# Residual tiles and three query-key groups turned by DMA transposes, low parts as pieces of their own

## The chip, the cores and the metric

The program runs on one core of one Trainium2 chip. The metric is the device time of one execution, in microseconds (us), the median of several runs.

## The reference

Two stacks on one sequence of 256 tokens with 2048 features, float32 throughout. The first has two layers, the second four, and each layer is a wide matrix product in, a mixer, and a matrix product back onto the residual `x`:

```python
def hybrid_layer(x, ...):                       # twice
    p = rms_norm(x, norm_g) @ w_in
    qk, v, o, z_a, ig, fg, xb, z_b = jnp.split(p, SPLIT_AT, axis=-1)
    qk = jax.nn.silu(causal_dwconv(qk, qk_conv))      # 4 taps along the sequence
    h = mlstm_chunkwise(q, k, v, i_pre, log_f)        # then gate, normalise per head
    xc = causal_dwconv(xb, lru_conv_w) + lru_conv_b
    y_b = rg_lru(xc, ...) * jax.nn.silu(z_b)
    return x + jnp.concatenate([y_a, y_b], axis=-1) @ w_out

def second_block(x, mem, ...):                  # four layers, kinds A B C A
    z = rms_norm_2(x, norm_g[i]) @ w_in
    mix_out = gmlp_spatial_gating | forgetting_attention | differential_attention
    mem_out = memory_attention(mq, mk, mv)
    x = x + jnp.concatenate([mix_out, mem_out], axis=-1) * jax.nn.silu(gate) @ w_out[i]
```

## The kernel before, in words

All matrix products run in **blocks**. A block is two tiles of 128 rows by 512 columns of a weight matrix, 512 KB; eight blocks make a chunk (2048 rows by 512 columns), and there are 1104 blocks. Each float32 operand is split into a rounded high part and a low part, and a product is three TensorE matmuls: high by high (L1697), low by high (L1698), high by low (L1699). Two row groups of tokens, two tiles and three products make 12 matmuls a block.

The order of all work is written out by hand as numbered **slots**, one block to a slot, with small **pieces** hung on slots (`pl.piece(slot, kind, ...)` in `make_plan`). Every engine walks through the same slots in order, and in each slot does its own share of the block and then of the pieces:

- SyncE (SP) issues the load of the slot's block (L751). It waits first for `lo_done` of the block four earlier (`b - RING`, a ring of four). A piece `turn` issues a DMA transpose of 1024 columns of float32, taken as 2048 columns of 16 bits (L756).
- ScalarE (ACT) makes the high part of the block three ahead (`LEAD = 3`, `split`, L933), VectorE (DVE) the low part (L1249) when ACT's is done. ACT waits for `mm_done` of the block that held the buffer before, so it can't start before TensorE has begun the slot. Then both run their pieces.
- TensorE (PE) runs the block once its low part is there (`lo_done`), then its pieces.

The activations that enter a product have features on the partitions, so results (tokens on the partitions) have to be turned. There are two ways:

- `tp`: eight TensorE transposes of 128 by 128 into the banks `TR` (L1784), then high parts on ACT (L1028, L1030) and low parts on DVE. `qt` is the same for the attention's queries and keys; `ct` is the same for the convolution's input (L1766), which ACT copies into `XP` (L1088).
- `xbar`: a piece `apart` on ACT writes the 16-bit halves of the tile apart into a buffer of `APART` (L992); a piece `turn`, `ISSUE = 8` slots on in SP's walk, issues the transpose; a piece `join`, `JOIN = 5` slots on, lets ACT put the halves together again (L999), write the high part into `u` or `y` (L1008 to L1013) and DVE, in the same slot, the low part (L1325 or a scalar_tensor_tensor). In the kernel before only 18 output tiles of mixers (`o` into `y`) go this way.

The places that the prediction steps through:

- **The end of a layer** (five of them carry a next layer's input: both layers of the first stack, layers 0 to 2 of the second). With `h0` the slot where the last 32 blocks of `w_out` begin, the four residual tiles are complete after slots h0+14, +16, +24 and +32. In that slot DVE adds the product to `X` (`ox`, L1555), ACT squares it (`sq`, L974); one slot later is `tp` of that tile (`x0` to `x3`) into `u`. The next layer's first block is in slot h0+32, and takes x0 in its first two blocks, x1 in the next two, and so on.
- **The query-key part** of a first-stack layer: four chunks. With h the slot after a chunk: `cq` copies it to `XT` on ACT in slot h (L1078), `ct` in h+1, the convolution on DVE in h+2 (taps 3 and 2) and h+3 (taps 1 and 0), `cqs` in h+4: tanh on ACT, one multiplication on DVE into `QKB`. After the fourth come the gates: `gates_w` one slot after it, `gates_mm` on PE (32 matmuls, L1804 and L1805) four slots after it.

DVE's lines of the convolution are L1388 and L1386 (taps 3) and L1253, a helper `stt` for every scalar_tensor_tensor; ACT's tanh is L944, a helper too. So groups are told apart by their tiles.

Of the kernel before, what the change touches and what calls it, by code (L numbers as in the profile page):

```python
# [20 lines left out]
U16 = mybir.dt.uint16  # L21
# [4 lines left out]
P = 128  # L26
# [26 lines left out]
NPAR = 224  # L53
# [80 lines left out]

ISSUE, JOIN = 8, 5

# [98 lines left out]
def make_plan():  # L235
    pl = Plan()

    def tp(slot, src, ready, dst, kt0, gain):

        return pl.piece(slot, "tp", src=src, ready=ready, dst=dst, kt0=kt0, gain=gain)  # L240
# [6 lines left out]

    def xbar(slot, src, ready, dst, kt0, gain, buf):

        q = apart(slot, src, ready, buf)  # L250
        return pl.piece(slot + JOIN, "join", dst=dst, kt0=kt0, gain=gain, at=q, buf=buf)

# [46 lines left out]
    for l in range(2):  # L299
# [4 lines left out]
        for j in range(4):  # L304
            cq = pl.chunk(("w_in", l, COL_QK + CH * j, 0), "tok", "u", "cq", need=tiles(xt) if j == 0 else None)
            pl.piece(pl.here() + 1, "ct", to="cq", at=cq)
            for r in range(2):
                pl.piece(pl.here() + 2 + r, "conv", to="cq", r=r, l=l, taps=QC + 4 * j)
            pl.piece(pl.here() + 4, "cqs", j=j)
        pl.piece(base + 33, "gates_w", cols=16, weights=("w_in", l, COL_G))  # L310
# [60 lines left out]
        for j in range(4):  # L371
            if j >= 2:
                ox = pl.chunk(("w_out", l, CH * j, D), "tok", "y", "ox", j=j, store=False)
                oxs.append((ox, pl.here()))
            ox, o = oxs[j]
            pl.piece(o, "sq", j=j, ready=("ox_out", ox))
            xt.append(tp(o + 1, "x%d" % j, ("ox_out", ox), "u", 4 * j,
                         ("par2", FGN + 4 * j, 1) if l else ("par", NPAR + NG + 4 * j, 1)))

# [8 lines left out]
    for i in range(4):  # L388
# [45 lines left out]
        if kind == "A":  # L434
# [14 lines left out]
            for grp in range(3):  # L449
                pl.chunk(w_in + (CH * grp, 0), "tok", "u", "ge", to=("ug", grp))  # L450
                gate(grp)
                sv = pl.piece(pl.here() + 1, "sv", grp=grp)
                ts.append(tp(pl.here() + 4, "o", ("sv_out", sv), "y", 8, None) if grp == 2 else
                          xbar(pl.here() + 4, "o", ("sv_out", sv), "y", 4 * grp, None, "a"))
        else:
# [31 lines left out]
        for j in range(4):  # L487
            if j >= 2:
                ox = pl.chunk(("w_out_2", i, CH * j, 0), "tok", "y", "ox", j=j, store=i == 3)
                oxs.append((ox, pl.here()))  # L490
            ox, o = oxs[j]
            if i < 3:
                pl.piece(o, "sq", j=j, ready=("ox_out", ox))
                xt.append(tp(o + 1, "x%d" % j, ("ox_out", ox), "u", 4 * j,
                             ("par2", NG2 + 16 * (i + 1) + 4 * j, 1)))
    return pl.close()
# [22 lines left out]
def program(nc, A, out):  # L519
    pl = make_plan()  # L520
    V, SC_E, T, G = nc.vector, nc.scalar, nc.tensor, nc.gpsimd
    with ExitStack() as ctx:
# [38 lines left out]
        def view(t, at, *dims):  # L561
# [4 lines left out]
            if len(dims) == 3:  # L566
# [69 lines left out]
        APART = {"u0": (W, 8464, 9488), "u1": (W, 10512, 11536), "q": (W, 4612, 12560), "m": (W, 10512, 11536),  # L636
                 "a": (W, 6656, 7680), "b": (QKB, 0, 1024)}

# [43 lines left out]
        def wait(eng, name, p):  # L682
            if isinstance(p, Piece):
                p = (p.n + 1) * TIMES.get(name, 1)
            if p:
                eng.wait_ge(sem(name), p)
# [73 lines left out]
        def _(pool):  # L760
# [53 lines left out]
            for n in range(pl.here()):  # L814
                for p in pl.at[n]:
# [72 lines left out]
                    elif k == "wst_in":  # L888

                        wait(pool, "ox_out", p.last.get("ox"))  # L890
                        pool.dma_start(WS, A["a_w_s_2"][p.a].rearrange("h t s -> t h s")).then_inc(sem("ws_in"), 16)
                        wait(pool, "fn_out", 4)
# [30 lines left out]
        def _(act):  # L923
# [27 lines left out]
            for n in range(pl.here()):  # L951
# [6 lines left out]
                for p in pl.at[n]:  # L958
# [20 lines left out]
                    elif k == "apart":  # L979
# [3 lines left out]
                        if p.buf == "q":  # L983
                            wait(act, "mo_out", last.get("mo"))
                            act.wait_ge(sem("kv_st"), 16 * 8)
                            act.wait_ge(sem("tb_st"), 16)
                        else:
                            wait(act, "jn_lo", last.get(("join", p.buf)))
                        for t in range(2):
# [81 lines left out]
                    elif k in ("cq", "cx", "zb"):  # L1071
# [3 lines left out]
                        wait(act, "ct_pe", last.get("ct"))  # L1075
                        wait(act, "cz_pe", last.get("cz"))
                        for t in range(2):
                            i = SC_E.activation(XT[:, t], acc(p)[:, t], ACT.Copy, scale=RSTD["x"][:, t:t + 1])  # L1078
                        i.then_inc(sem("zb_out" if k == "zb" else k + "_x"), 1)
                    elif k == "ct":  # L1080
# [6 lines left out]
                        for j in range(2):  # L1087
                            i = SC_E.activation(XP[:, 2 * j:2 * j + 2, 3:259], TR[:, j].rearrange("p (a b) -> p a b", b=256),  # L1088
                                                ACT.Copy)
                        i.then_inc(sem("ct_out"), 1)  # L1090
                    elif k == "cqs":
                        wait(act, "cq_c", p)
# [140 lines left out]
        def _(dve):  # L1233
# [22 lines left out]
            for n in range(pl.here()):  # L1256
# [6 lines left out]
                for p in pl.at[n]:  # L1263
# [37 lines left out]
                    elif k == "tp":  # L1301
                        hi, lo = ACTS[p.dst]
                        for j in range(4):
# [10 lines left out]
                            if j % 2:  # L1314
                                i.then_inc(sem("tp_lo"), 1)
                    elif k == "join":
                        hi, lo = ACTS[p.dst]
# [54 lines left out]
                    elif k == "conv":  # L1372
                        wait(dve, "ct_out", last["ct"])

# [184 lines left out]
                    elif k == "fnorm":  # L1559
                        dve.wait_ge(sem("fg_in"), 16)  # L1560
                        wait(dve, "rs_hr", last["rs"])
                        wait(dve, "tp_pe", last["tp"])
                        cs = slice(CH * p.j, CH * p.j + CH)
                        for t in range(2):
# [370 lines left out]
```

## Time and profile before

| what | value |
|---|---|
| median of 3 runs | 3285.38 us (3285.24 to 3286.81) |
| the profiled execution | 3287.08 us, its span 3285.3 us |
| PE busy | 3274.6 us, 100% of the span |
| DVE busy | 2085.7 us, 63% |
| ACT busy | 1748.3 us, 53% |
| POOL busy | 173.9 us, 5% |
| granted TensorE clock | 0.999 of full |
| moved by DMA | 626.77 MB, mean 191 GB/s |
| DMA transposes issued by SP | 18 |

The profile is of one execution. The busy share of an engine tells how much it had to do, the chain that ended last tells which engine set the end, and the timeline of a few slots tells how far ahead of PE the other two engines run. A matmul's duration is longer than its distance to the next one, since matmuls are pipelined; distances between starts are what counts on PE.

### The profile page before, as it was taken

Reading aid. Unit: us, or ns where it says so; the run is one execution under the profiler, and the core shown is the slowest. Engines: PE = TensorE matmul, PEld = TensorE weight load, DVE = VectorE, ACT = ScalarE, POOL = GpSimd, SP = SyncE. Lnnn points to the kernel's source line nnn. Section 1 sums busy time; section 2 is a strip of 40 time slices with the busy share of each in tenths; the row PEclk is TensorE's granted clock in tenths of the full one; section 3 lists DMA queues with packets and bytes.
Section 4 is the critical chain, followed back from the end, with each engine's and each line's share of the span. In section 5 each row is a group of like instructions: output and inputs, shape, how many; then the busy total and the mean of one; then the engine's idle time right before and its main releaser. Section 6 shows DMA issues by size and latency. Waiting matters only on the chain.

```text
span 3285.3 us, 39697 instructions
## 1 busy us (share of the span) xinstructions
PE 3274.6 (100%) x15310; PEld 2728.1 (83%) x15310; DVE 2085.7 (63%) x2843; ACT 1748.3 (53%) x2322; POOL 173.9 (5%) x241
## 2 busy tenths in 40 slices
PE   9999999999999999999999999999999999999999
PEld 7888888888888888888888888888888888888887
DVE  6557655756757755657667665665565677757564
ACT  5554555546654455546655564455544555545563
POOL 2000000000000000000000000000000322200000
PEclk9999999999999999999999999999999999999999
DMA  8665666565565566565567665566656566665565
GB/s 273 211 200 172 207 190 188 192 191 175 182 185 179 187 198 194 185 200 174 184 197 223 186 209 181 170 178 187 193 181 190 168 181 180 193 207 186 183 199 173
DMA packets 352060, 626.77 MB, mean 191 GB/s; under 512 B 58428, under 2 KB 60804, under 8 KB 351488
## 3 DMA queue, kind: packets, MB, share of 16 engines
q1 hardware_dynamic: 339248, 590.49, 58.1%
q0 software_dynamic: 10336, 27.45, 2.7%
q10 hardware_dynamic: 2288, 6.30, 0.5%
q8 instruction: 121, 1.98, 0.3%
q14 instruction: 67, 0.55, 0.1%
HBM read 608.10 MB, written 6.62 MB: 187 GB/s over the span
## 4 chain that ended last, share of the span: by engine, by line
PE 98%; DVE 1%; DMA 0%; ACT 0%; issue 0%; SPq 0%; ACTq 0%
PE acc L1697 30%; PE acc L1699 30%; PE acc L1698 30%; PE tr L1784 1%; PE nm L1887 1%; PE tr L1766 1%; PE tr L1697 0%; PE tr L1699 0%; PE tr L1875 0%; PE tr L1698 0%; PE sc L1861 0%; DMA weights_raw<-in_w_mem_kv_dram 0%; PE sc L1852 0%; DVE weights_lo L1249 0%; PE tr L1887 0%; PE sc L1866 0%
## 5 line engine op out<-in xcount | busy, mean ns | idle before, releaser
L1249 DVE TENSOR_TENSOR weights_lo<-weights_raw,weights_hi 128x1024 fp32r<-128x1024 f32 x1103 | 1343.9, 1230 | 922.7 <-ACT weights_hi L933 918.7
L933 ACT ACTIVATE weights_hi<-weights_raw 128x1024 fp32r<-128x1024 f32 x1103 | 1160.5, 1058 | 1079.0 <-PE acc L1699 1034.0
L1697 PE MATMUL acc<-weights_hi,u_hi 128*128 128x512 f32 x3136 | 1238.2, 395 | 0.0
L1699 PE MATMUL acc<-weights_hi,u_lo 128*128 128x512 f32 x3136 | 1222.8, 390 | 0.0
L1698 PE MATMUL acc<-weights_lo,u_hi 128*128 128x512 f32 x3136 | 1221.6, 390 | 0.0
L1697 PEld LDWEIGHTS acc<-weights_hi,u_hi 128*128 128x128 f32 x3136 | 589.2, 188 | 123.8 <-issue 4.3
L1699 PEld LDWEIGHTS acc<-weights_hi,u_lo 128*128 128x128 f32 x3136 | 588.9, 188 | 123.6
L1698 PEld LDWEIGHTS acc<-weights_lo,u_hi 128*128 128x128 f32 x3136 | 589.4, 188 | 119.1
L1697 PE MATMUL acc<-weights_hi,y_hi 128*128 128x512 f32 x1280 | 502.6, 393 | 1.3 <-DVE y_lo L1253 1.2
L1699 PE MATMUL acc<-weights_hi,y_lo 128*128 128x512 f32 x1280 | 498.7, 390 | 0.0
L1698 PE MATMUL acc<-weights_lo,y_hi 128*128 128x512 f32 x1280 | 498.2, 389 | 0.0
L1697 PEld LDWEIGHTS acc<-weights_hi,y_hi 128*128 128x128 f32 x1280 | 240.4, 188 | 51.8 <-DVE y_lo L1253 2.2
L1699 PEld LDWEIGHTS acc<-weights_hi,y_lo 128*128 128x128 f32 x1280 | 240.3, 188 | 50.2
L1698 PEld LDWEIGHTS acc<-weights_lo,y_hi 128*128 128x128 f32 x1280 | 240.5, 188 | 48.2
L812 POOL TENSOR_TENSOR smalls<-smalls 128x8 f32<-128x8 f32 (+3 forms) x39 | 59.3, 1520 | 1693.9 <-DVE smalls L1333 585.6
L1253 DVE SCALAR_TENSOR_TENSOR work<-work,params_one 128x256 f32<-128x256 f32 x192 | 80.2, 479 | 1.1
L1253 DVE SCALAR_TENSOR_TENSOR work<-work 128x512 f32<-128x512 f32 (+4 forms) x85 | 71.4, 852 | 7.4 <-ACT work L1212 5.6
L974 ACT ACTIVATE work<-x_rows 128x512 f32<-128x512 f32 x64 | 40.5, 633 | 54.7 <-DVE x_rows L1555 51.1
L1202 ACT ACTIVATE work<-tr 128x384 f32<-128x384 f32 (+1 forms) x40 | 21.3, 533 | 87.0 <-PE tr L1875 87.0
L1253 DVE SCALAR_TENSOR_TENSOR work<-work,smalls 128x512 f32<-128x512 f32 (+1 forms) x96 | 59.8, 664 | 1.2
L944 ACT ACTIVATE work<-tr,params_one 128x256 f32<-128x256 f32 x64 | 25.1, 476 | 48.6 <-PE tr L1699 48.6
L801 POOL DMA_DIRECT2D work<-bias_scratch x96 | 46.4, 491 | 4.2 <-POOL work L909 4.2
(279 smaller groups left out, 1931.3 us busy)
## 6 DMA issues: line engine op xcount, KB each, us to landing
weights_raw<-in_w_in_dram SPq DMA_DIRECT2D x384, 512.0 KB, 3.7
weights_raw<-in_w_out_dram SPq DMA_DIRECT2D x256, 512.0 KB, 4.4
weights_raw<-in_a_w_in_dram SPq DMA_DIRECT2D x176, 512.0 KB, 4.2
weights_raw<-in_b_w_in_dram SPq DMA_DIRECT2D x112, 512.0 KB, 3.7
weights_raw<-in_c_w_in_dram SPq DMA_DIRECT2D x112, 512.0 KB, 4.3
weights_raw<-in_w_mem_kv_dram SPq DMA_DIRECT2D x63, 512.0 KB, 4.8
kv_scratch<-work ACTq DMA_DIRECT2D x8, 512.0 KB, 5.4
qk_tiles<-in_w_a_dram POOLq DMA_DIRECT2D x8, 512.0 KB, 4.4
```

What stands on the lines that cost most here:

```text
L801: pool.dma_start(BT[h % 2][TBC * a:TBC * a + TBC], bass.AP(tensor=tbd.tensor, offset=h * TBC * 384 + P - 1 - TBC * a, ap=[[383, TBC], [1, ...
L812: G.tensor_tensor(dst, src, MH_[:, 0:src.shape[1]], ALU.pow).then_inc(sem(gives), 1)
L933: SC_E.activation(WH[:, b % RING], RAW[:, b % RING], ACT.Copy).then_inc(sem("hi_done"), 1)
L974: i = SC_E.activation(JK, X[:, t, CH * p.j:CH * p.j + CH], ACT.Square, accum_out=SSQ[:, 4 * t + p.j:4 * t + p.j + 1])
L1249: V.tensor_tensor(WL[:, b % RING], RAW[:, b % RING], WH[:, b % RING].bitcast(F32), ALU.subtract).then_inc(sem("lo_done"), 1)
L1253: return V.scalar_tensor_tensor(out=dst, in0=a, scalar=scalar, in1=b, op0=op0, op1=op1)
L1697: T.matmul(dst, hi_l, hi_r, start=start, stop=False, **kw)
L1698: T.matmul(dst, hi_l, lo_r, start=False, stop=False, **kw)
L1699: return T.matmul(dst, lo_l, hi_r, start=False, stop=stop, **kw)
L1766: m = T.transpose(TR[:, j // 2, (j % 2) * 256 + t * P:(j % 2) * 256 + t * P + P], XT[:, t, j * P:j * P + P], ID)
L1784: m = T.transpose(TR[:, j // 2, (j % 2) * 256 + t * P:(j % 2) * 256 + t * P + P], src[:, t, j * P:j * P + P], ID)
L1887: m = T.matmul(dst[:, P * t:P * t + P], PTB[:, P * blk:P * blk + P], vv[:, kt, P * p.j:P * p.j + P], start=e == 0, stop=e == len(terms) - 1)
```

## The change

Residual tiles x0, x1 and x2 of the five layer ends go through `xbar` (buffers u0, u1, u0; x2 joined one slot earlier than the others), x3 stays on PE. Query-key groups 0 to 2 go through `apart` and `turn` and a new piece `cjoin` that writes `XP` on ACT, with the convolution two slots after it; group 3 stays on PE. The DVE part of every `join` becomes a piece `low`, two slots later. The first mixer tile of layers of kind A gets a buffer `a0`. A few waits are added for the new buffers.

```diff
-ISSUE, JOIN = 8, 5
+ISSUE, JOIN, LOW = 8, 5, 2
...
-    def xbar(slot, src, ready, dst, kt0, gain, buf):
+    def xbar(slot, src, ready, dst, kt0, gain, buf, join=JOIN):
         q = apart(slot, src, ready, buf)
-        return pl.piece(slot + JOIN, "join", dst=dst, kt0=kt0, gain=gain, at=q, buf=buf)
+        p = pl.piece(slot + join, "join", dst=dst, kt0=kt0, gain=gain, at=q, buf=buf)
+        pl.piece(slot + join + LOW, "low", at=p, buf=buf)
+        return p
...
-            pl.piece(pl.here() + 1, "ct", to="cq", at=cq)
-            for r in range(2):
-                pl.piece(pl.here() + 2 + r, "conv", to="cq", r=r, l=l, taps=QC + 4 * j)
-            pl.piece(pl.here() + 4, "cqs", j=j)
+            if j == 3:
+                pl.piece(pl.here() + 1, "ct", to="cq", at=cq)
+                for r in range(2):
+                    pl.piece(pl.here() + 2 + r, "conv", to="cq", r=r, l=l, taps=QC + 4 * j)
+                pl.piece(pl.here() + 4, "cqs", j=j)
+            else:
+                q = apart(pl.here() + 1, "xt", ("cq_x", cq), "q")
+                pl.piece(pl.here() + 5, "cjoin", at=q, buf="q")
+                for r in range(2):
+                    pl.piece(pl.here() + 7 + r, "conv", to="cq", r=r, l=l, taps=QC + 4 * j, at=q)
+                pl.piece(pl.here() + 9, "cqs", j=j)
...
-            xt.append(tp(o + 1, "x%d" % j, ("ox_out", ox), "u", 4 * j,
-                         ("par2", FGN + 4 * j, 1) if l else ("par", NPAR + NG + 4 * j, 1)))
+            gain = ("par2", FGN + 4 * j, 1) if l else ("par", NPAR + NG + 4 * j, 1)
+            xt.append(tp(o + 1, "x3", ("ox_out", ox), "u", 12, gain) if j == 3 else
+                      xbar(o + 1, "x%d" % j, ("ox_out", ox), "u", 4 * j, gain, "u%d" % (j % 2), 4 if j == 2 else JOIN))
...
-                          xbar(pl.here() + 4, "o", ("sv_out", sv), "y", 4 * grp, None, "a"))
+                          xbar(pl.here() + 4, "o", ("sv_out", sv), "y", 4 * grp, None, "a" if grp else "a0"))
...
+                    elif k == "cjoin":
+                        act.wait_ge(sem("half_t_q"), 16 * (p.at.nth + 1))
+                        wait(act, "cx_c", last.get("cx"))
+                        wait(act, "cq_c", last.get("cqs"))
+                        for t in range(2):
+                            to = XP[:, :, 3 + P * t:3 + P * t + P].bitcast(U16).rearrange("p f (k s) -> p s f k", s=2)
+                            i = SC_E.activation(to, turned("q")[:, 8 * t:8 * t + 8].rearrange("p (s f) k -> p s f k", s=2),
+                                                ACT.Copy)
+                        i.then_inc(sem("cj_out"), 1)
...
-                    elif k == "join":
+                    elif k == "low":
+                        p = p.at
                         hi, lo = ACTS[p.dst]
...
                     elif k == "conv":
-                        wait(dve, "ct_out", last["ct"])
+                        if p.at:
+                            wait(dve, "cj_out", last["cjoin"])
+                        else:
+                            wait(dve, "ct_out", last["ct"])
+                        if p.to == "cq":
+                            wait(dve, "cq_out", last.get("cqs"))
```

The second stack's layers 0 to 2 have the same edit of the residual tiles as the first's. `apart` waits for the last `low` of its buffer instead of the last `join`; the pieces that write `XT` (`cq`, `cx`, `zb`) and the final norm `fnorm` wait for the last `apart` (`half_in`); the load of the spatial weights (`wst_in`, on POOL) waits for the last `low`.

## Rows read from the trace of the kernel before

**Rows 1.** The page: busy time, and the chain that ended last.

```profile
PE 3274.6 (100%) x15310; PEld 2728.1 (83%) x15310; DVE 2085.7 (63%) x2843; ACT 1748.3 (53%) x2322; POOL 173.9 (5%) x241
...
PE 98%; DVE 1%; DMA 0%; ACT 0%; issue 0%; SPq 0%; ACTq 0%
```

**Rows 2.** Waits of PE after its start: waited for, us, times, longest.

```profile
PE tr L1875 <- DVE work L1253: 1.7, 1, 1.7
PE acc L1697 <- DVE y_lo L1253: 1.2, 3, 0.7
```

**Rows 3.** Timeline of a quiet slot: block, both splits, the fourth block.

```profile
947.21 0.39 PE L1697 MATMUL acc<-weights_hi,y_hi 128*128 128x512 f32 x1
...
947.47 1.06 ACT L933 ACTIVATE weights_hi<-weights_raw 128x1024 fp32r<-128x1024 f32 x1 [1.66 <-PE acc L1699]
...
948.56 1.23 DVE L1249 TENSOR_TENSOR weights_lo<-weights_raw,weights_hi 128x1024 fp32r<-128x1024 f32 x1 [1.50 <-ACT weights_hi L933]
...
955.37 0.39 PE L1697 MATMUL acc<-weights_hi,u_hi 128*128 128x512 f32 x1
```

**Rows 4.** PE's group of the transposes of `X`; busy us, mean ns, idle before.

```profile
L1784 PE MATMUL tr<-constants_sb,x_rows 128*128 128x128 f32 x224 | 29.6, 275 | 0.0
```

**Rows 5.** Timeline of PE, first matmuls of two blocks, one block between.

```profile
243.25 0.39 PE L1697 MATMUL acc<-weights_hi,u_hi 128*128 128x512 f32 x1
...
249.59 0.39 PE L1697 MATMUL acc<-weights_hi,u_hi 128*128 128x512 f32 x1
```

**Rows 6.** Timeline of ACT at one `xbar`: apart, a split, join, next splits.

```profile
1212.67 2.00 ACT L992 ACTIVATE work<-work 128x1024 uint16<-128x1024 uint16 x2
1214.57 1.05 ACT L933 ACTIVATE weights_hi<-weights_raw 128x1024 fp32r<-128x1024 f32 x1
...
1225.65 2.58 ACT L999 ACTIVATE work<-work 128x1024 uint16<-128x1024 uint16 x2 [0.42 <-DMA work<-work]
1229.88 1.99 ACT L933 ACTIVATE weights_hi<-weights_raw 128x1024 fp32r<-128x1024 f32 x2
```

**Rows 7.** Transposes (L756) to landing, on SP; loads; waits for loads.

```profile
DMA to landing us min/median/max: 5.4/6.7/8.3
...
1217.32 4.74 SPq L756 DMA_TRANSPOSE work<-work  x1
...
2340.36 3.31 SPq L756 DMA_TRANSPOSE qk_tiles<-qk_tiles  x1
...
weights_raw<-in_w_in_dram SPq DMA_DIRECT2D x384, 512.0 KB, 3.7
...
ACT weights_hi L933 <- DMA weights_raw<-in_w_in_dram: 6.6, 9, 0.9
```

**Rows 8.** ACT and DVE, slots of x0 and x1 (h0+14 starts at 900.97).

```profile
906.17 1.04 ACT L933 ACTIVATE weights_hi<-weights_raw 128x1024 fp32r<-128x1024 f32 x1
...
912.40 0.64 ACT L974 ACTIVATE work<-x_rows 128x512 f32<-128x512 f32 x1 [2.77 <-DVE x_rows L1555]
...
913.79 1.04 ACT L933 ACTIVATE weights_hi<-weights_raw 128x1024 fp32r<-128x1024 f32 x1
...
909.96 1.22 DVE L1249 TENSOR_TENSOR weights_lo<-weights_raw,weights_hi 128x1024 fp32r<-128x1024 f32 x1
...
916.01 1.65 DVE L1253 SCALAR_TENSOR_TENSOR u_lo<-tr,params_one,u_hi 128x256 fp32r<-128x256 f32 x4
```

**Rows 9.** Timeline of DVE's convolution in two slots, and ACT's tanh after it.

```profile
985.54 1.13 DVE L1388 TENSOR_SCALAR work<-work,params_one 128x256 f32<-128x256 f32 x4
...
988.41 1.23 DVE L1249 TENSOR_TENSOR weights_lo<-weights_raw,weights_hi 128x1024 fp32r<-128x1024 f32 x1
...
992.97 1.06 ACT L944 ACTIVATE work<-work 128x1024 f32<-128x1024 f32 x1 [4.04 <-DVE work L1253]
```

**Rows 10.** The one stall: DVE behind ACT's join, and the window 2617 to 2626.

```profile
2612.08 1.43 DVE L1325 TENSOR_TENSOR y_lo<-qk_tiles,y_hi 128x256 fp32r<-128x256 f32 x4 [1.73 <-ACT y_hi L1008]
...
2617.00:2626.00 9.00, 7.29 (x31) 5.22 (x30) 7.82 (x14) 5.00 (x11) 6.17 (x12) 0.81 0.64 189
```

More of the change, by code:

```diff
@@ L493, in make_plan @@
                 pl.piece(o, "sq", j=j, ready=("ox_out", ox))
-                xt.append(tp(o + 1, "x%d" % j, ("ox_out", ox), "u", 4 * j,
-                             ("par2", NG2 + 16 * (i + 1) + 4 * j, 1)))
+                gain = ("par2", NG2 + 16 * (i + 1) + 4 * j, 1)
+                xt.append(tp(o + 1, "x3", ("ox_out", ox), "u", 12, gain) if j == 3 else
+                          xbar(o + 1, "x%d" % j, ("ox_out", ox), "u", 4 * j, gain, "u%d" % (j % 2), 4 if j == 2 else JOIN))
     return pl.close()
@@ L636, in program @@
         APART = {"u0": (W, 8464, 9488), "u1": (W, 10512, 11536), "q": (W, 4612, 12560), "m": (W, 10512, 11536),
-                 "a": (W, 6656, 7680), "b": (QKB, 0, 1024)}
+                 "a": (W, 6656, 7680), "a0": (W, 8704, 5632), "b": (QKB, 0, 1024)}
         def halves(buf):
@@ L890, in _ @@
                         wait(pool, "ox_out", p.last.get("ox"))
+                        wait(pool, "jn_lo", p.last.get("low"))
                         pool.dma_start(WS, A["a_w_s_2"][p.a].rearrange("h t s -> t h s")).then_inc(sem("ws_in"), 16)
@@ L987, in _ @@
                         else:
-                            wait(act, "jn_lo", last.get(("join", p.buf)))
+                            wait(act, "jn_lo", last.get(("low", p.buf)))
                         for t in range(2):
@@ L1076, in _ @@
                         wait(act, "cz_pe", last.get("cz"))
+                        wait(act, "half_in", last.get("apart"))
                         for t in range(2):
@@ L1562, in _ @@
                         wait(dve, "tp_pe", last["tp"])
+                        wait(dve, "half_in", last["apart"])
                         cs = slice(CH * p.j, CH * p.j + CH)
```

## Prediction

> **What bounds the kernel now.** I read the page first. PE is busy for 3274.6 of 3285.3 us, and the chain that ended last lies on PE for 98% [rows 1]: PE sets the end, while DVE at 63% and ACT at 53% have room on the average. Then the waits of PE: after its start one of 1.7 us and three that add up to 1.2 [rows 2]. PE has no idle time to win, only work; whatever is taken off it is gained, if nothing late takes its place.
>
> So I looked how far ahead the other engines run, in the timeline of a quiet slot [rows 3]. The block starts at 947.21, ACT's split at 947.47 (it waits for PE), DVE's at 948.56, ending at 949.79; the block it is for starts at 955.37. The pace is 8.16 / 3 = 2.72 us a slot and **the slack is 955.37 - 949.79 = 5.58 us**. A piece that makes DVE's split later than that stops PE. Average shares don't show this; the local sums below do.
>
> **What goes: transposes on PE.** 15 residual tiles and 6 query-key groups, eight transposes each, leave PE, which never waited before those of `X` [rows 4]. Two blocks with such a group between them take 249.59 - 243.25 = 6.34 us, against 2 x 2.72 = 5.44 [rows 3, 5]: 0.90 us a group. 21 x 0.90 = **18.9 us gained**, all on the path.
>
> **What is added on ACT and SP.** From one transfer of the existing kind [rows 6]: `apart` takes 1214.57 - 1212.67 = 1.9 us; `join` with its high parts 1229.88 - 1225.65 = 4.25, of which 2.5 for putting together; further splits follow at 1.0. SP needs 3.3 to 4.7 us to issue a transpose, and it lands 5.4 to 8.3 us after issue, median 6.7 [rows 7]. The short issue belongs to a turn that came late in its slot, with little queued ahead. The turns of the change come late too; I take 6.0, with ends 5.4 and 6.7. SP takes up a turn right after the load that waits for DVE's split of the slot after `apart`, about 0.4 us after that split. ACT's `cjoin` isn't in the trace; it is the same two copies, 2.5 us.
>
> A turn also makes SP's next loads leave 3.3 to 4.7 us later. ACT waited for loads of `w_in` only nine times, 6.6 us in all, with such turns among them [rows 7], so I cost it at nothing, covered by the ring of four; without that cover it is the fourth rival.
>
> The trace has the 512 KB loads of `w_in` at 3.7 us to landing and the transposes of as many bytes at 6.7 [rows 7]. The Trainium skill says otherwise: transposing DMAs are as fast as regular ones on trn2 (Advanced Engine Details and Errata, X-Bar Transpose). Weighed as the fifth rival.
>
> **The end of a layer, five times.** Time 0 is the start of slot h0+14. Today the square of x0 is over at 5.2 (906.17 - 900.97), DVE adds the next residual 2.4 after its split's start, and ACT's square takes 913.79 - 912.40 = 1.39 [rows 8]. With `apart` (1.9) in place of `tp`, ACT gets to its split of slot h0+16 at 5.2 + 1.0 + 1.9 = 8.1, the add of x1 is over at 11.6, its square at 13.0. From there ACT has no idle time: four splits and `apart` (5.8) to 18.7; `join` of x0 to 23.0; two splits to 24.9; `join` of x1 to 29.2; two splits, and DVE has x2 at 33.7, where it would be 31.0 with nothing late. Square to 35.1, split, `apart` from 36.05 to 37.95, split; DVE's split ends at 40.25. So far PE notices nothing (40.8 would do). The turn leaves at 40.7 and lands at 46.7 (46.1 to 47.4). The piece that waits for it is the `join` in slot h0+29. Queued behind it on ACT is the split of slot h0+30, and DVE and PE wait for that: `join` ends at 50.95, split and DVE's split 2.3 later at 53.25, and PE needs them at 19 x 2.72 = 51.7. **A stall of 1.6 us** (1.0 to 2.6).
>
> DVE then has a split (1.15), `low` of x2 (1.65, the same four operations as at 916.01 [rows 8]), a split (1.15) and the add of x3 (1.25): 5.2 us. PE comes to the transposes of x3 2.72 us after its stall: **a wait of 2.4 us**. Even with nothing late before, a landing of 6 leaves 1.4 of it. The one stop of 1.7 us in the trace let the granted clock fall: 0.81 over the 9 us from 2617 to 2626 [rows 10] is 3.4 us at 1.2 in place of 2.4 GHz, work of at most 1.7 us lost. I take 1.0 a layer end (0 to 1.7). Together 5.0 us (3.4 to 6.7), times five **25 us** (17 to 34).
>
> **The query-key part, twice.** The chunks come every 8 slots, 21.76 us, and form a chain, since the tanh of a group stands before the next group's `apart` on ACT. From tanh to tanh: tanh 1.0, `apart` 1.9, split and DVE's split 2.3, to the turn 0.4, landing 6.0, `cjoin` 2.5, two splits of ACT and DVE's split 3.4, first half of the convolution 988.41 - 985.54 = 2.9, split and second half 992.97 - 988.41 = 4.6 [rows 9]: 25.0 us (24.4 to 25.7). **The chain is longer than its eight blocks** by 3.2 us (2.6 to 3.9), twice over. The first group's convolution ends at 28.8 after its chunk (turn at 8.6, landing 15.3, `cjoin` to 17.8, the rest at PE's pace), 7.1 into a slot, and PE notices nothing up to 10.88 less a split, 9.7. The third stands at 7.1 + 6.4 = 13.5, less 0.9 for the transposes that group 3 keeps on PE: 2.9 us lost, and 0.3 for the gates behind. 3.2 a layer (1.7 to 5.2), **6.4 us** for two (3.4 to 10.4). A slower clock eats its own next stall here; no term.
>
> **Low parts two slots later.** In the kernel before DVE stood 1.73 us at a join before its low parts, and the attention step after it came late: the one stall of 1.7 us [rows 2, 10], with up to 1.7 for the clock. ACT is still held by that join. I take **-1.3 us** (-3.4 to 0). The new waits (`half_in`, `jn_lo`, `cq_out`) are for work some slots back: nothing, covered by those slots; uncovered, a wait costs what is counted above as lateness.
>
> **The sum.** -18.9 - 1.3 + 6.4 + 25 = **+11.2 us** on the execution of 3287.1 us, whose span is 3285.3. The median of the runs is 3285.4; 3285.4 + 11.2 = **3296.6 us**. Its own range is -1.9 to +25.5: 3283 to 3311. A measurement of this kernel can tell about 0.2%, 6.6 us, from no change.
>
> **The rivals.** (1) The forecast: the third residual join and the add of x3 pinch. For it: ACT has no idle time for 20 us in my sum. Against: it hangs on differences of 1 to 3 us. Chance 0.50, of which 0.10 within 0.2%.
> (2) Not slower: the slack holds at the layer ends. Place: the `join` of slot h0+29. PE has no wait at x3 if its data lands within 15.4 us of the start of slot h0+24; that needs x2 on time (turn at 38.1 above) and a landing under 4.6, and with 5.4 costs 0.75 a layer end. -18.9 - 1.3 + 3.7 + 3.4 = -13.1: 3272.3 us. For it: landings of 5.4 exist [rows 7]. Chance 0.28.
> (3) Nothing stalls, since the 5.58 us [rows 3] cover every piece: -20.2, 3265.2 us. Chance 0.08.
> (4) SP's turns make weight loads late: the turns of x0 and x1 are two slots, 5.4 us, apart and hold SP twice 4.7, and ACT's split then waits about 4 us for its block. 4 x 5 on top of (1): 3316.6 us. Against it: rows 7, as above. Chance 0.11.
> (5) Transposes land as weight loads do, 3.7 us. Then no stall at h0+30, 1.7 + 1.0 left at x3 five times, 1 us in the q chain: -18.9 - 1.3 + 13.5 + 1 = -5.7, 3279.7 us. The median of 6.7 speaks against it. Chance 0.03. (It is the skill's rule of above.)
>
> **The numbers.** The likeliest is (1): 3296.6. The range leaves out (3) and a part of what lies beyond (4): 3266 to 3320. Faster by over 0.2%: 0.28 + 0.08 = 0.36. Within: 0.10 + 0.03 = 0.13. Slower: 0.40 + 0.11 = 0.51.
>
> **What the profile would show.** Right: L1784 on `x_rows` 104 times for 224 and L1766 144 times for 192; five waits of PE's L1784 for DVE's `x_rows` of about 2.4 us; waits of PE for DVE's `weights_lo` of 1 to 2.6 us at the layer ends and some in the query-key parts; half clock after them; ACT waiting for a DMA before the join. Wrong: PE's waits as small as before (2, 3), or ACT's splits waiting for `weights_raw` (4). The prediction fails if late turns land in under 5 us, or if ACT's chain from h0+16 to h0+24 has idle time that I don't see.

## The result, and the profile after

The changed kernel takes **3295.95 us** (median of 7 runs, 3295.61 to 3298.01); the kernel before takes 3285.94 us in the same comparison (7 runs, 3285.24 to 3287.66). The ratio is **1.0031, with a 95% interval of 1.0021 to 1.0042**: slower by 10 us. The forecast was 3296.6 us. The profiled execution took 3295.62 us, its span is 3293.8 us; the one of before had 3287.08 and 3285.3.

From the page of the kernel after: span, busy times, and the chain that ended last.

```profile
span 3293.8 us, 39485 instructions
...
PE 3263.2 (99%) x15142; PEld 2710.6 (82%) x15142; DVE 2080.0 (63%) x2843; ACT 1828.7 (56%) x2394; POOL 173.7 (5%) x241
...
PE 91%; DVE 3%; ACT 3%; DMA 1%; issue 1%; SPq 0%; ACTq 0%; DVEq 0%
```

Against [rows 1], PE has 168 instructions fewer (21 x 8) and is busy for 11.4 us less, yet the span is 8.5 us longer. The chain shows where it went: DVE, ACT and DMA now hold 7% of it, where they held 1%. The averages of DVE and ACT don't tell: 63% and 56%.

The waits of PE after its start (waited for: us, times, longest):

```profile
PE acc L1726 <- DVE weights_lo L1271: 10.4, 10, 1.5
PE tr L1813 <- DVE x_rows L1583: 10.3, 5, 2.1
...
PE tr L1904 <- DVE work L1275: 1.6, 1, 1.6
```

Neither of the first two stood in the trace of before [rows 2]. The second is the wait for the add of x3, once at each of the five layer ends; the first is the lateness of DVE's splits, five times at layer ends and otherwise mostly in the query-key parts. The third is the old stall, and it is still there.

PE's groups of transposes (busy us, mean ns, idle before), which answer to [rows 4]:

```profile
L1813 PE MATMUL tr<-constants_sb,x_rows 128*128 128x128 f32 x104 | 15.8, 299 | 10.4 <-DVE x_rows L1583 10.3
...
L1795 PE MATMUL tr<-constants_sb,work 128*128 128x128 f32 x144 | 18.7, 273 | 0.0
```

**One layer end.** ACT's timeline (start, duration, engine, line, and in brackets the idle time before and its releaser), from `apart` of x2 on:

```profile
1699.46 1.99 ACT L1004 ACTIVATE work<-x_rows 128x1024 uint16<-128x1024 uint16 x2
...
1709.78 2.57 ACT L1011 ACTIVATE work<-work 128x1024 uint16<-128x1024 uint16 x2 [3.41 <-DMA work<-work]
...
1713.99 2.94 ACT L945 ACTIVATE weights_hi<-weights_raw 128x1024 fp32r<-128x1024 f32 x3
```

SP's queue in the same stretch, with the turn between the weight loads:

```profile
1704.10 3.57 SPq L767 DMA_TRANSPOSE work<-work  x1
1707.72 12.83 SPq L762 DMA_DIRECT2D weights_raw<-in_a_w_in_dram  x6
```

DVE behind it:

```profile
1715.07 2.36 DVE L1271 TENSOR_TENSOR weights_lo<-weights_raw,weights_hi 128x1024 fp32r<-128x1024 f32 x2 [7.44 <-ACT weights_hi L945]
1717.35 1.67 DVE L1275 SCALAR_TENSOR_TENSOR u_lo<-work,params_two,u_hi 128x256 fp32r<-128x256 f32 x4
1718.93 1.22 DVE L1271 TENSOR_TENSOR weights_lo<-weights_raw,weights_hi 128x1024 fp32r<-128x1024 f32 x1
1720.07 1.27 DVE L1583 TENSOR_TENSOR x_rows<-x_rows,acc 128x512 f32<-128x512 f32 x2
```

And PE, which stops twice:

```profile
1716.44 0.47 PE L1726 MATMUL acc<-weights_hi,u_hi 128*128 128x512 f32 x1 [1.10 <-DVE weights_lo L1271]
...
1721.49 1.06 PE L1813 MATMUL tr<-constants_sb,x_rows 128*128 128x128 f32 x8 [2.07 <-DVE x_rows L1583]
```

Read it from the end. PE's transposes of x3 wait for an add (1720.07), which stands on DVE behind three splits and `low` of x2 (the first of these splits is the one that PE waits for at 1716.44); all of these wait for ACT's splits from 1713.99 on, and that one for the `join` that began at 1709.78. ACT had been idle for 3.41 us before it, waiting for a transfer that SP had issued at 1704.10, 5.68 us earlier. DVE was idle for 7.44 us: it was not short of time, it was held.

**Block starts.** Matched one by one between the two traces, the distances between PE's blocks put the difference of the spans, +8.5 us, together like this:

| Place | forecast, us | measured, us |
|---|---|---|
| 21 groups of transposes less | -18.9 | -18.9 (0.90 each) |
| query-key parts, two layers | +6.4 | +6.9 (3.4 and 3.5) |
| five layer ends | +25 | +22.5 (5.9, 3.6, 4.4, 4.9, 3.6) |
| the stall near 2620 | -1.3 | -1.6, in this execution |
| rest | 0 | -0.4 |

### The profile page after: what moved, and what is told of

Its sections match the earlier page's. It is cut to its first block, busy times and chain, and to the rows that moved or that the text cites. A ratio compares the mean times of both kernels' runs of the same rounds, so it can differ in the third digit from the quotient of the medians.

```text
span 3293.8 us, 39485 instructions
## 1 busy us (share of the span) xinstructions
PE 3263.2 (99%) x15142; PEld 2710.6 (82%) x15142; DVE 2080.0 (63%) x2843; ACT 1828.7 (56%) x2394; POOL 173.7 (5%) x241
## 4 chain that ended last, share of the span: by engine, by line
PE 91%; DVE 3%; ACT 3%; DMA 1%; issue 1%; SPq 0%; ACTq 0%; DVEq 0%
PE acc L1726 28%; PE acc L1728 28%; PE acc L1727 28%; DVE weights_lo L1271 2%; DMA work<-work 1%; ACT weights_hi L945 1%; PE tr L1813 1%; PE nm L1916 1%; DVE work L1275 1%; ACT work L1004 1%; PE tr L1726 0%; PE tr L1728 0%; PE tr L1904 0%; PE tr L1727 0%; PE tr L1795 0%
## 5 line engine op out<-in xcount | busy, mean ns | idle before, releaser
L1011 ACT ACTIVATE work<-work 128x1024 uint16<-128x1024 uint16 x54 | 69.4, 1352 | 21.0 <-DMA work<-work 20.9
```

The source lines that it names most:

```text
L1011: i = SC_E.activation(to, turned(p.buf)[:, 8 * t:8 * t + 8].rearrange("p (s f) k -> p s f k", s=2), ACT.Copy)
```

## The experiments

All are edits of the changed kernel. Each was timed against the kernel before, whose medians in these comparisons lie between 3285.3 and 3285.6 us.

### Which part costs: residual tiles or query-key groups

**e1_q_on_pe**, all query-key groups back on PE:

```diff
-            if j == 3:
+            if j >= 0:
```

> The changed kernel with one part undone: all four query-key groups are turned on PE again, with the convolution right behind, as before the change; residual tiles and low parts stay as changed. Theory A (late splits: in the changed kernel's trace PE loses 3.4 and 3.5 us in the two query-key parts, since the chain tanh, apart, turn, cjoin, convolution is longer than eight blocks): 48 transposes come back, 6 x 0.9 = 5.5 us, and 6.9 us of stalls go: 1.4 us under the changed kernel, about 3294.5 us. Rival B (the transposing DMAs themselves cost, by holding SP and the queue, each of the 21 the same 27.5 / 21 = 1.3 us): +5.5 - 7.9 = 2.4 us under, 3293.6 us. The total can't tell these apart; the waits can: under A the query-key parts have no wait of PE for weights_lo left and those at the layer ends stay at 1.0 to 1.6 us.

Measured: 3295.75 us (3293.07 to 3296.57), ratio 1.0028 (1.0017 to 1.0039); profiled span 3291.3.

**e2_x_on_pe**, all residual tiles back on PE (in both stacks):

```diff
-            xt.append(tp(o + 1, "x3", ("ox_out", ox), "u", 12, gain) if j == 3 else
+            xt.append(tp(o + 1, "x%d" % j, ("ox_out", ox), "u", 4 * j, gain) if j >= 0 else
```

> The changed kernel with the other part undone: all residual tiles are turned on PE again; query-key groups and low parts stay as changed. Theory A: 15 groups of transposes come back, 13.7 us, and what the five layer ends lose in the changed kernel's trace goes, 22.5 us (splits 6.7, the wait for the add of x3 11.7, small stalls and slow clock 4.1): 8.8 us under the changed kernel, about 3287 us, level with the kernel before. Rival B (1.3 us for each transposing DMA): +13.7 - 19.6 = 5.9 us under, 3290 us. PE's waits at the layer ends are gone, those in the query-key parts stay at 3.4 us a layer.

Measured: 3286.86 us (3286.59 to 3288.89), ratio 1.0004 (0.9995 to 1.0013); span 3286.7.

**e3_low_only**, both edits together; of the change only the pieces `low`, the buffer `a0` and the waits are left:

> The changed kernel with residual tiles and query-key groups all turned on PE again: of the change only the low parts as pieces of their own, two slots after the join, remain (with the buffer a0 and the waits). Theory A: 18.9 us of transposes are back, all stalls at the layer ends and in the query-key parts are gone, and what is left is the one stall of the kernel before at 2620 us, which in the changed kernel is 1.6 us smaller: 3285.4 - 1.6 = 3283.8 us. Rival E (that difference was chance of the transfer's landing, not the low parts): 3285.4 us, and the wait of PE there is 1.7 us or so as before.

Measured: 3285.70 us (3284.98 to 3288.05), ratio 1.0000 (0.9992 to 1.0009); span 3283.2.

PE's waits in e1, then in e2:

```profile
PE tr L1813 <- DVE x_rows L1583: 10.3, 5, 2.1
PE acc L1726 <- DVE weights_lo L1271: 5.2, 5, 1.5
```

```profile
PE acc L1726 <- DVE weights_lo L1271: 4.0, 5, 1.0
```

The layer ends make the kernel slower: with the residual tiles alone (e1) all of the 10 us are there, with the query-key groups alone (e2) 1.2 us over e3. The forecast said -5.4 + 6.4 = +1.0 for the query-key part, and -13.5 + 25 = +11.5 for the residual tiles; e1 less e3 is +10.05, and after less e2 is +9.1. For the query-key part e2 less e3 gives 1.2 and after less e1 only 0.2; either lies within the intervals, some 3 us wide to each side. The two lists of waits nearly add up to after's (10.3; 5.2 + 4.0 against 10.4), so the parts hardly touch each other. The time of e2 fits theory A (3287) and not rival B (3290). The time of e1 lies above both numbers; there the waits decide, and they do it as A said: in e1 all five waits for a split are at layer ends, in e2 none is.

**e3 came out other than I had expected**: I had given the low parts a gain of 1.3 us, and the median of e3 shows none (the interval, 3 us to either side, would not exclude 1.3; the traces tell more). The stall of before and of e3, PE's timeline, first before, whose window at half clock stands in [rows 10], then e3:

```profile
2620.37 0.52 PE L1875 MATMUL tr<-constants_sb,work 128*128 128x128 f32 x3 [1.71 <-DVE work L1253]
```

```profile
2619.88 0.52 PE L1904 MATMUL tr<-constants_sb,work 128*128 128x128 f32 x3 [1.52 <-DVE work L1275]
```

The table of the window 2617 to 2626 of e3 (busy us and count for PE, weight loads, DVE, ACT and POOL, then granted clock, DMA share, GB/s):

```profile
2617.00:2626.00 9.00, 7.47 (x38) 5.60 (x38) 8.32 (x17) 5.15 (x12) 6.60 (x14) 1.00 0.58 175
```

The wait is as long as it was (1.52 against 1.71); what is gone is the half clock behind it (1.00 against 0.81). That isn't a property of the kernel: in e2 and e9 (below) a wait of 1.8 or 1.5 us at this place is followed by half clock again, in e10 one of 1.9 us is not. The profiled execution of before took 3287.08 us, 1.7 more than the median of its runs, 3285.4, and 1.7 us is what 3.4 us at half clock cost. Nor is it an accident of that one execution: of the 69 executions of before in these comparisons 18 show a mean granted clock of 0.999, and these are just the ones over 3286.6 us; the other 51 show 1.000. Of e3's eleven, three do. So the kernel of before loses this 1.7 us in about one execution in four, and the median hardly sees it.

### Moving the join of x2

The forecast says that the `join` of x2, in slot h0+29, holds ACT's split of slot h0+30 and, through it and `low`, the add of x3. So I moved one or the other. All four edits are in the last argument of this call of `xbar`, in both stacks (e5 and e10 also give `xbar` an argument `low`, the distance from `join` to `low`):

```diff
-                      xbar(o + 1, "x%d" % j, ("ox_out", ox), "u", 4 * j, gain, "u%d" % (j % 2), 4 if j == 2 else JOIN))
+                      xbar(o + 1, "x%d" % j, ("ox_out", ox), "u", 4 * j, gain, "u%d" % (j % 2), 6 if j == 2 else JOIN))
```

**e4_x2_join6**, the edit above: `join` in slot h0+31, `low` in h0+33.

> The changed kernel with one number changed: the join of residual tile x2 stands 6 slots after its apart in place of 4, so its low part is 8 after, behind the add of x3. The same DMAs and instructions in another order. Theory A: the join no longer holds ACT's split of slot h0+30, and DVE adds x3 before the low part of x2: both stalls of the layer ends go, 6.7 + 11.7 us and 2.4 of slow clock, about 20.7 us: 3275 us, faster than the kernel before by 0.3%. Rival B (the DMA transposes themselves, or late weight loads behind them): no change, 3296 us.

Measured: 3292.35 us (3290.79 to 3296.34), ratio 1.0019 (1.0010 to 1.0029); span 3294.6. **That is 17 us above the number of my theory, and nearer to rival B's 3296**; the stall of the split of slot h0+30 is gone at all five ends, but the wait for the add of x3 has grown:

```profile
PE tr L1813 <- DVE x_rows L1583: 12.4, 5, 2.9
PE acc L1726 <- DVE weights_lo L1271: 6.5, 7, 2.0
```

ACT's timeline of e4 at an end, and DVE's:

```profile
2502.10 1.06 ACT L945 ACTIVATE weights_hi<-weights_raw 128x1024 fp32r<-128x1024 f32 x1 [2.82 <-DMA weights_raw<-in_c_w_in_dram]
2503.07 2.58 ACT L1011 ACTIVATE work<-work 128x1024 uint16<-128x1024 uint16 x2
...
2507.29 1.04 ACT L945 ACTIVATE weights_hi<-weights_raw 128x1024 fp32r<-128x1024 f32 x1
```

```profile
2508.37 1.22 DVE L1271 TENSOR_TENSOR weights_lo<-weights_raw,weights_hi 128x1024 fp32r<-128x1024 f32 x1 [3.95 <-ACT weights_hi L945]
2509.51 1.28 DVE L1583 TENSOR_TENSOR x_rows<-x_rows,acc 128x512 f32<-128x512 f32 x2
```

Two things that I had overlooked. The add of x3 stands on DVE behind the split of slot h0+32, and the `join` in h0+31 holds exactly that one (2507.29, 2508.37, 2509.51). And the transfer was no longer what ACT waited for: the `join` starts without idle time, but the split in front of it had waited 2.82 us for its **weight load**, which SP had issued after the turn. At this end the slack that the later slot gave was taken by a late load, the mechanism of rival (4) of the prediction.

**e5_x2_low4**, `join` left in h0+29, only `low` of x2 moved from h0+31 to h0+33, behind the add of x3:

```diff
-        pl.piece(slot + join + LOW, "low", at=p, buf=buf)
+        pl.piece(slot + join + low, "low", at=p, buf=buf)
...
-                      xbar(o + 1, "x%d" % j, ("ox_out", ox), "u", 4 * j, gain, "u%d" % (j % 2), 4 if j == 2 else JOIN))
+                      xbar(o + 1, "x%d" % j, ("ox_out", ox), "u", 4 * j, gain, "u%d" % (j % 2), *((4, 4) if j == 2 else ())))
```

> The changed kernel with the low part of x2 alone moved two slots later, from h0+31 to h0+33, behind DVE's add of x3; the join stays in slot h0+29. It parts the two stalls of a layer end. Theory A: the stall of the split (1.0 to 1.6 us, five times) stays, the wait of PE for the add of x3 shrinks from 2.1 us by the 1.65 us of the low part to about 0.5 to 0.7, and the slow clock behind it (two of five ends) goes: 8.2 + 2.4 = 10.6 us under the changed kernel, 3285.4 us. Rival C (the wait for x3 comes from ACT's join, not from DVE's order): the wait stays at 2.1 us and the time at 3296 us.

Measured: 3286.09 us (3283.76 to 3288.07), ratio 1.0000 (0.9991 to 1.0009); span 3284.9. The wait for x3 falls from 10.3 to 2.4 us in five, that is by 1.6 each, the length of `low`; the stalls of the split stay:

```profile
PE acc L1726 <- DVE weights_lo L1271: 11.0, 12, 1.5
...
PE tr L1813 <- DVE x_rows L1583: 2.4, 5, 0.5
```

10 us are gained by moving four short instructions of DVE behind another; 7.9 of them are this wait. In its profile there is no stretch at half clock, where after has two (3.2 us). Together that is 11.1 us, more than the 8.9 us between the two spans: part of it is lost again, most of all in a new stop of 1.5 us for a split ten blocks after the second layer end (1746.82), where after has none. e10 and e11 stop for the same block, for 1.0 and 1.6 us. What stands before it on ACT is the next layer's mixer; why PE reaches it too early there and not in after, no run separates.

**e9_x2_join5**, `5 if j == 2`: `join` in h0+30, `low` in h0+32.

> The changed kernel with the join of x2 in slot h0+30 in place of h0+29 (low part in h0+32, which DVE does after the add of x3). With the join in h0+31 ACT's split of that slot had waited 2.8 us for its weight load, and the join then held the split of h0+32, on which the add of x3 hangs. Theory A2 (what counts is when the join ends against the split of slot h0+32): here the late loads pass while the join waits for its data, landing 5.7 us after the turn as in the changed kernel; the join ends about 4.3 us later, two splits and the add of x3 4.5 us after that: PE's stall for the split goes, its wait for x3 becomes 0.5 to 1 us: about 3278 us. Rival D (late weight loads behind the turn set the end of x3 here too): wait of 2.5 us as with h0+31, 3292 us.

Measured: 3277.65 us (3275.70 to 3279.39), ratio 0.9976 (0.9967 to 0.9985); span 3276.0.

**e10_x2_join7**, `*((7, 1) if j == 2 else ())`: `join` in h0+32, `low` in h0+33, both behind the add of x3.

> The changed kernel with the join of x2 in slot h0+32 and its low part in h0+33: in slot h0+32 the split stands before the join on ACT, so the add of x3 on DVE waits for neither the join nor the landing. Theory A2: no wait of PE for x3 and no stall of h0+30, -22.5 us, with up to 0.5 us for the late start of x2's low part: about 3274 us. Rival D (late weight loads behind the turn): ACT's splits of h0+30 and h0+31 still wait 1 to 3 us for their blocks; if that reaches the add of x3, PE waits 1 us or more there and the time is 3279 us or above.

Measured: 3277.87 us (3275.60 to 3280.53), ratio 0.9977 (0.9967 to 0.9986); span 3274.9.

PE's waits, e9, then e10:

```profile
PE acc L1726 <- DVE weights_lo L1271: 4.0, 6, 1.0
PE tr L1813 <- DVE x_rows L1583: 3.0, 5, 1.1
```

```profile
PE acc L1726 <- DVE weights_lo L1271: 6.2, 8, 1.1
...
PE tr L1904 <- DVE work L1275: 1.9, 1, 1.9
```

Both are faster than the kernel before, by 7.6 and 7.4 us, and 18 us faster than the change as it was made. e9 came out as expected (3278). e10 didn't quite: in it the wait for x3 has left the list and the split of h0+30 stops nothing, as theory A2 said, but the time is 3.9 us above A2's 3274. About 3.3 us of e10's waits are the query-key parts, which after has too; the others, 2.8 us in four stops, come behind three of the layer ends (the longest, 1.1 us, at 966.02). ACT's waits for the loads of `w_in` in after, in e10, and those for `a_w_in` in e10; before had 6.6 us for `w_in`, 0.9 at most [rows 7]:

```profile
ACT weights_hi L945 <- DMA weights_raw<-in_w_in_dram: 19.6, 15, 2.9
```

```profile
ACT weights_hi L945 <- DMA weights_raw<-in_w_in_dram: 30.1, 20, 4.4
ACT weights_hi L945 <- DMA weights_raw<-in_a_w_in_dram: 22.8, 14, 4.1
```

SP's turns do make loads late: in e3, without the new turns, the waits for `w_in` are 7.1 us, in e1 with those of the residual tiles 13.1, in e2 with those of the query-key groups 21.2. Where the `join` waits for its own transfer anyway (after), ACT reaches the next loads late too, and they show no cost of their own; the less the join waits, the more of them comes to light. In e10, on the way to the stop at 966.02, ACT runs without idle time from a split that had waited for its load (951.45) through the `join` to the split behind it.

### The query-key chain

**e6_cqs10**, the tanh of groups 0 to 2 one slot later, behind the next group's `apart`:

```diff
-                pl.piece(pl.here() + 9, "cqs", j=j)
+                pl.piece(pl.here() + 10, "cqs", j=j)
```

> The changed kernel with the piece cqs of query-key groups 0 to 2 one slot later (ten slots after the chunk in place of nine), so that a group's tanh no longer stands before the next group's apart on ACT. Nothing else is moved and nothing is left out. Theory A (a chain from tanh to tanh of 25 us against eight blocks of 21.76 us): the chain is cut, apart starts at PE's pace, all groups stand where the first does, and the 6.9 us that PE loses in the two query-key parts go down to under 1: about 3290 us. Rival B (turn and cjoin are late for another reason, say SP held by its own turn): the stalls stay, 3296 us.

Measured: 3288.80 us (3287.50 to 3290.73), ratio 1.0010 (1.0001 to 1.0019); span 3287.8. ACT at the second group, in after and in e6:

```profile
246.59 1.06 ACT L956 ACTIVATE work<-work 128x1024 f32<-128x1024 f32 x1 [3.16 <-DVE work L1275]
247.56 1.99 ACT L1004 ACTIVATE work<-work 128x1024 uint16<-128x1024 uint16 x2
...
258.76 2.61 ACT L1110 ACTIVATE work<-work 128x1024 uint16<-128x1024 uint16 x2 [4.17 <-DMA work<-work]
```

```profile
243.12 1.99 ACT L1004 ACTIVATE work<-work 128x1024 uint16<-128x1024 uint16 x2
...
246.38 1.06 ACT L956 ACTIVATE work<-work 128x1024 f32<-128x1024 f32 x1 [0.33 <-DVE work L1275]
...
256.23 2.61 ACT L1110 ACTIVATE work<-work 128x1024 uint16<-128x1024 uint16 x2 [1.85 <-DMA work<-work]
```

In after ACT stands idle for 3.16 us for the convolution, with the next `apart` queued behind its tanh; in e6 `apart` goes first, 4.4 us earlier, and the chain from group to group is cut. The first layer's query-key part has no stall left, the second some 0.9 us of 3.5. That is 6.0 of the 6.9 us of the table above; the medians differ by 7.15 us, with intervals of about a tenth of a per cent, 3 us, on either ratio. So the chain was the cause of most of that term.

### The two remedies together

**e12_join5_cqs10** is e9 with e6's edit, **e11_join7_cqs10** is e10 with it.

> The changed kernel with the join of x2 in h0+30 (low part in h0+32) and cqs ten slots after its chunk. With the join in h0+30 alone the time was 3277.65 us and with cqs alone it fell by 7.2 us from 3295.95. If the two are apart they add: 3277.65 - 7.2 = 3270.5 us, against the 3271.7 us measured with the join in h0+32; the waits for x3 of 0.5 to 1.3 us at the five layer ends stay, and the weight loads that come late by up to 4 us with h0+32 come late by less. Rival D (late loads behind the turns take back what cqs gives): 3274 us or above.

Measured: 3273.63 us (3272.53 to 3274.60), ratio 0.9964 (0.9951 to 0.9978). That is 3.1 us above the sum and 0.4 below rival D's bound; with an interval of 4 us to either side it decides between neither. The waits for x3 stay, 3.6 us in five.

> Both edits of the two runs before together: join of x2 in h0+32 with its low part in h0+33, and cqs ten slots after its chunk. If the two losses are apart from each other they add: 3296 - 22 - 6.5 = 3267.5 us, 0.55% under the kernel before; that is the 18.9 us of transposes with nothing late in their place. If a common cause (SP's turns, the DMA queue) stands behind both, the gain is less than the sum of the two.

Measured: **3271.66 us** (3270.57 to 3272.82), ratio **0.9959 (0.9947 to 0.9972)**; span 3271.0. Its waits of PE:

```profile
PE acc L1726 <- DVE weights_lo L1271: 3.9, 6, 1.6
...
PE tr L1813 <- DVE x_rows L1583: 0.2, 1, 0.2
```

It beats both kernels, the one before by some 14 us. 18.9 us of transposes have left PE; what it doesn't get of them is mostly the 3.9 us of stalls, from late splits. I had expected 3267.5, from the numbers that e6 and e10 were expected to show. With what they did show, 7.15 and 18.1 us under the change, the sum is 3270.7, within 1 us of the measured time: the miss is e10's of above.

## Why the prediction was right

The forecast came out in its sign and its mechanism: the third residual `join` and the add of x3 pinch, as the likeliest of the rivals said. Its size, +11.2 us, lies inside the measured interval of 7 to 14 us; that the number came within 0.7 us is luck. In the two profiled executions the terms add up to 8.5 us, the forecast's five layer ends being 2.5 us too high. But the profiled execution of before stood 1.1 us above the median of this comparison and that of after 0.3 us below its own, so the medians differ by 10.0; and the base was 3285.9, not 3285.4. Step by step:

- **Transposes off PE.** 0.90 us a group in both traces, all of it on the path, 104 and 144 transposes in the two groups: right.
- **The five layer ends, forecast 5.0 each, measured 4.5 on average.** The stall of the split of slot h0+30: forecast 1.6, measured 1.64, 1.27, 1.54, 0.99 and 1.21, mean 1.33. Landing was the size that was off: I took 6.0 us; at the five ends it was 5.4 to 5.7. (The upper end that I gave this stall, 2.6, was miscounted: with a landing of 6.7 the prediction's own steps give 53.95 - 51.68 = 2.3.) The wait for the add of x3: forecast 2.4, measured as 2.35 of lateness each time (2.1 of it idle). That e5 takes away 1.6 of it by moving `low`, and e10 all of it by moving `join` and `low`, shows that the queue on DVE was named rightly.
- **The clock: forecast 1.0 an end, measured 0.64 in the profiled execution.** It was half at two of the five ends only, 1.6 us each. Its mean granted clock is 0.999, as in two others of the seven; the other four have 0.998, so they lost more. (With the same ends, e6's profile has three such stretches, e1's two.) Small stalls at the joins of x0 and x1, 0.3 and 0.5 us at two ends, weren't in my sum.
- **The query-key chain.** Forecast 25.0 us from tanh to tanh; measured 25.4 (246.59 to 272.00) and 24.4 (272.00 to 296.38). The loss, 3.2 a layer by the forecast, is 3.4 and 3.5. One detail was wrong: the second group's convolution already stops PE (two blocks, 2.5 us), I had reckoned with the third. (The first group's landing, 8.6 to 15.3, was taken there as 6.7 in place of the 6.0 stated.) e6 shows the cause.
- **The low parts: the term that was wrong.** Forecast -1.3, measured 0 in the median (e3). The step that failed is "with up to 1.7 for the clock": the stretch at half clock is in about one execution in four, the profiled one among them. I took it out of the sum, and then added the sum to the median of the runs, which hardly had it. That `low` would shorten the wait of PE was wrong as well: it stays at 1.5 to 1.9 us in all these kernels.
- **Late loads, costed at nothing.** Right for the change as it was made, but the reason given, cover by the ring of four, was wrong: ACT's waits for `w_in` rose from 6.6 to 19.6 us. They were hidden behind the join's wait for the transpose, at the end shown above; e4 pays for them, and e10 in part. Rival (4) was a true mechanism that another one covered. It was sized too high: it would have put 4 us an end on top, and after shows nothing on top.
- **Rival (5), transposes that land like loads.** Here is how long they took from issue to landing in after (median, last number):

```profile
weights_raw<-in_w_in_dram SPq DMA_DIRECT2D x384, 512.0 KB, 4.1
...
work<-work SPq DMA_TRANSPOSE x33, 5.8
```

The Trainium skill says that transposing DMAs are as fast as regular ones on trn2 (Advanced Engine Details and Errata, X-Bar Transpose). Taken from the issue to the landing, this trace doesn't agree: 5.8 against 4.1 us. But 3.6 us of a transpose's time, the median, is SP issuing it, against 0.37 us for a load of weights; at the end shown above the `join` began 2.1 us after the issue was over (1704.10 + 3.57 to 1709.78). So the lateness lies in the issue; how fast the data move, no run separates.

- **Rival (2), the slack holds,** asked for a landing under 4.6 us, and in after none was under 5.3. e9 and e10 get most of its gain (3277.7 and 3277.9 us against its 3272.3) in another way, by where the `join` stands. The change was one slot of one piece away from being a gain; I had said that the forecast hung on differences of 1 to 3 us. Rival (3), that 5.58 us of slack cover every piece, is out by PE's waits.

What stays open: why the clock fell at some stops and not at others of the same length, and how much of the small stalls that e10 and e11 keep is due to late loads.

## What to carry to other kernels

Work that is taken off the bounding engine is gained only if the detour fits between two deadlines. Look at which short pieces are queued on each engine between a late transfer and the next piece that the bounding engine waits for, and ask of each whether it must stand in front of it: here the order of `join`, `low` and an add was worth 18 us, and the order of a tanh and a copy 7, out of a saving of 18.9. Before a stall at half clock is put into a sum, compare the profiled execution with the median of the runs, and look in how many executions the granted clock is lower: what most of them don't have can't be won in the median.

## What the runs showed of the hardware that was not expected

- A transposing transfer holds SP's queue for its issue, some ten times as long as a load of weights does (368 ns, the median), and the loads behind it come late. In after, the durations of the turns on SP (ns, min/median/max) are

```profile
L767 SPq DMA_TRANSPOSE work<-work x33: 3324/3576/5193, 226.2 to 3173.9; - x33
```

  and a split's wait for a load reaches 4.4 us in e10 and e11, although the loads go into a ring of four buffers.

- Stops of PE of much the same length are followed by half clock or not. The windows around three layer ends in after; in all three PE waited first for a split (1.64, 1.27 and 0.99 us late), then 2.1 us for x3. The last three values are the granted clock, the DMA share and GB/s:

```profile
956.00:965.00 9.00, 6.95 (x28) 5.66 (x27) 6.51 (x13) 4.80 (x10) 0.00 (x0) 0.81 0.59 180
1715.00:1724.00 9.00, 5.83 (x29) 4.42 (x28) 6.43 (x10) 4.52 (x9) 0.00 (x0) 1.00 0.59 173
2506.00:2516.00 10.00, 7.92 (x33) 6.34 (x32) 7.17 (x12) 5.85 (x11) 0.00 (x0) 0.83 0.61 197
```

  Near 2620 a wait of 1.5 us left the clock at 2.4 GHz in e3, and one of 1.5 us let it fall to 1.2 GHz in e9. In the profiles of e5 and e10, with shorter stops at the layer ends, there is no such stretch, in e4's there are four. Even the same kernel differs between executions: before has one such stop, and by the mean clock of its 69 executions half clock comes in about one of four. So the cost of a stop, 0 or 1.6 us on top of its length, can't be read from its length alone.
